# Block attention in a streaming encoder kernel: heads in pairs, another order of the score chain, the block mask as four contraction rows, and splits of half the width

## The chip, the cores and the metric

One core of one Trainium2 chip. The metric is the device time of one execution in microseconds (us), the median of the runs shown; one more execution was profiled. TensorE (PE) multiplies, ScalarE (ACT), VectorE (DVE) and GpSimd (POOL) compute on the side, SyncE (SP) issues the weight transfers.

## The reference, cut to what matters

Two layers of an encoder run over 512 prompt frames and 32 sample frames (T = 544 columns). Each layer projects x, runs three branches A (latent attention), B (a gated recurrence) and C (a gated MLP), merges them with three sigmoid gates and ends with a SwiGLU block. The change touches branch A over the prompt frames:

```
s = (einsum('bqhr,bkr->bhqk', q_lat, ckv) + einsum('bqhd,bkd->bhqk', q_rope, krope)) * MLA_SCALE
mask = (k_pos[None, :] // 64) <= (q_pos[:, None] // 64)
p = softmax(where(mask, s, -1e30))                      # 8 heads, 512 x 512
o_lat = einsum('bhqk,bkr->bqhr', p, ckv)
y_a = einsum('bshr,rhv->bshv', o_lat, w_uv) @ w_pa
m = sig(gA) * y_a + sig(gB) * (B @ w_pb) + sig(gC) * (C @ w_pc);  x = LN(alpha * x + m @ w_o)
```

## The kernel before

**Big products.** Activations lie with features on partitions and the 544 columns in two halves of 272. Every float32 weight and activation is split into a rounded high part and a low part, and a product is three matmuls: high x high, low x high, high x low (`wide`, L482). Weights come in units of up to 128 x 1024 values: SP loads them into one of four `raw` slots, ScalarE copies the high part to `whi` (`next_hi`, `hi_part`), VectorE subtracts to get `wlo` (`next_lo`, `lo_part`), each in two buffers. A unit's split on ScalarE waits until the unit before the last one is used. Results go to two PSUM tiles `acc` in turn (`tile`); smaller products go to four PSUM banks in turn (`group`), and the user of a bank waits until its last reader is through.

**Gate-B stage** (units U_MB to U_MA). The order of all engines is written out in `merge_b_order`. Per row r of 4: the gate unit of column block 2r (8 parts of one contraction block, six matmuls each), the B product w_pb (4 parts), the same for column block 2r + 1, with the next pair of heads in between (`head_pair`: two q products and one k product, whose results ScalarE and VectorE turn into `qp` and `kp`; this is called a turn below). After each of the 24 parts of a row one slot of small steps is threaded in. Row r handles heads 2r and 2r + 1, each with four query blocks of 128 (index e = 4h + c). For one e: `scores` (q x k over c + 1 key blocks, 96 contraction rows, plus a bf16 product of 1 and -1e30 that masks a corner of the last block, L713 and L714), the row maximum on VectorE (`maxima`), the exponential on ScalarE (`exps`), the division on VectorE (`normalise`), transpositions of the probabilities (`probs_to_rows`, L720), the copy to SBUF on VectorE (`rows`), the value product with 64 output rows (`attend`, L728), and its copy on ScalarE (`heads_out`).

**Gate-A merge** (units U_MA, then U_PA). After the gate A units, with the sample frames' attention between them, eight units of w_pa are multiplied (4 contraction blocks each, so 512 of the 1024 columns are used, though all 1024 are split). For each, VectorE does two merging operations (`ga`, `m`), the low part of m (`ml`) and the split of the next unit; POOL, which scales x for the residual, runs beside it.

**POOL's queue** issues the small transfers: state in and out, then the caches (`ctm`, `krc`) once the B branch's `ybl` is written.

Of the kernel before, what the change touches and what calls it, by code (L numbers as in the profile page):

```python
# [24 lines left out]
BF16 = mybir.dt.bfloat16  # L25
U8 = mybir.dt.uint8
ALU = mybir.AluOpType
# [3 lines left out]
P = 128  # L31
# [48 lines left out]

def merge_b_order():

    order, n = [("pair", U_MB, 0), ("w_uk", 0)], U_MB + 1
    for r in range(4):
        b = 8 * r
        S, T_, V = (lambda i, name=name: (name, b + i) for name in ("scores", "rows", "values"))
        small = [[S(0)], [S(1)], [("latent_q", r)], [T_(0)], [S(2)], [T_(1), V(0)],
                 [S(3)], [T_(2)], [V(1)], [S(4)], [T_(3)], [V(2)], [S(5)], [T_(4)], [V(3)],  # L90
                 [S(6), T_(5)], [V(4)], [S(7)], [T_(6)], [V(5)],
                 [T_(7)], [V(6)], [V(7)], [("w_uk", r + 1)] if r < 3 else []]
        at_ = 0
        while at_ < len(small):
            pair, c, part = unit_mb(n)
            if pair is not None:
                order.append(("pair", n, pair))
            else:
                parts = 4 if part else 8
                order.append(("unit", n))  # L100
                for k in range(parts):
                    order.append(("part", n, k))
                    if k == parts - 1:
                        order.append(("done", n, c, part))
                    order += small[at_]
                    at_ += 1
            n += 1
    return order


def host_constants():

    i = np.arange(P)
    ident = np.eye(P, dtype=np.float32)
    upper = (i[:, None] <= i[None, :]).astype(np.float32)
    mq = np.zeros((P, P), np.float32)
    mk = np.zeros((P, P), np.float32)
    mq[0, :64] = 1.0
    mk[0, 64:] = MASKED
# [7 lines left out]
    consts = np.concatenate([ident, upper, mq, mk, rot, late], 1).astype(np.float32)  # L127
# [3 lines left out]
    return np.ascontiguousarray(consts), np.ascontiguousarray(masks.astype(np.float32))  # L131
# [8 lines left out]
def program(nc, A, OUT, ctx):  # L140
# [8 lines left out]
    cst = sb("cst", [P, 4 * P + T + 1])  # L149
# [7 lines left out]
    mqk = sb("mqk", [P, 2, P], BF16)  # L157
    mq, mk = mqk[:, 0, :], mqk[:, 1, :]
    rot, late = cst[:, 4 * P:4 * P + T], cst[:, 4 * P + T:4 * P + T + 1]
# [51 lines left out]
    pr, pT = at_off("pr", 87040, [P, 2, NP]), at_off("pT", 91136, [P, 2, NP])  # L211
# [29 lines left out]
    for s in range(RAW):  # L241
        PER[f"load{s}"] = count[s] - (16 if s == 0 else 0)
    PER.update({
        "tile_free0": 0, "tile_free1": 0, "group_ready": 216,
        "group_free0": 54, "group_free1": 54, "group_free2": 54, "group_free3": 54,
# [17 lines left out]
        "v_out": 16,  # L263
# [25 lines left out]
    DMA_SEMS = {"load0", "load1", "load2", "load3", "vec_load", "cm_load", "s_load", "s_out", "ktm_out",  # L289
# [22 lines left out]
    def flat_view(t):  # L312

        return acc[t % 2][:, 0:T].rearrange("p (b c) -> p b c", b=2)

# [130 lines left out]
    def _(pe):  # L446
# [258 lines left out]
        def scores(layer, e):  # L705

            h, c = divmod(e, 4)
            j, nk = h % 2, (c + 1) * P
            g = group(f"s{e}", layer)
            if e % 8 == 0:  # L710
                pe.wait_ge(*tile_freed(f"k{h // 2}", layer))
                pe.wait_ge(*at("ql_rope", layer, h + 2))
            pe.matmul(g[:, 0:nk], qp[0:QD, j, c * P:(c + 1) * P], kp[0:QD, j, 0:nk], start=True, stop=False)  # L713
            pe.matmul(g[:, nk - P:nk], mq, mk, start=False, stop=True).then_inc(*inc("group_ready"))  # L714

        def probs_to_rows(layer, e):
            g = group(f"t{e}", layer)
            pe.wait_ge(*at("a_prob", layer, e + 1))
            for k in range(e % 4 + 1):
                last = pe.transpose(g[:, k * P:(k + 1) * P], pr[:, e % 2, k * P:(k + 1) * P], ident)  # L720
            last.then_inc(*inc("group_ready"))

        def attend(layer, e):
            h, c = divmod(e, 4)
# [276 lines left out]
    def _(act):  # L1001
# [121 lines left out]
        with act.Fori(0, DEPTH) as l:  # L1123
# [140 lines left out]
            def exps(e):  # L1264

                nk = (e % 4 + 1) * P
                act.wait_ge(*at("a_bias", l, e + 1))
                if e >= 2:
                    act.wait_ge(*group_ready(f"t{e - 2}", l))
                act.activation(pr[:, e % 2, 0:nk], gbank(f"s{e}")[:, 0:nk], ACT.Exp, bias=small[:, 52 + e % 2:53 + e % 2],  # L1270
                               scale=SCALE, accum_out=small[:, 54 + e % 2:55 + e % 2]).then_inc(*group_free(f"s{e}"))

            def heads_out(e):
                h, c = divmod(e, 4)
                act.wait_ge(*group_ready(f"a{e}", l))
                copy(att[64 * (h % 2):64 * (h % 2) + 64, h // 2, c * P:(c + 1) * P], gbank(f"a{e}")[0:DV, 0:P]).then_inc(*group_free(f"a{e}"))
# [47 lines left out]
            def cached_keys(part):  # L1324
                for c in range(4 * part, 4 * part + 4):
                    act.wait_ge(*group_ready(f"cT{c}", l))
                    if c == 0:
                        act.wait_ge(*group_ready("a31", l))
# [36 lines left out]
            for c in range(KD):  # L1365
# [6 lines left out]
                if c < 2:  # L1372
                    cached_keys(c)
                    if c == 1:
                        act.wait_ge(*group_freed("a31", l))
# [56 lines left out]
    def _(dve):  # L1432
# [13 lines left out]
        def next_lo(l, n):  # L1446
# [11 lines left out]
            elif U_MB <= n < U_MA:  # L1458
# [3 lines left out]
                else:  # L1462
# [7 lines left out]
                       ALU.subtract).then_inc(*inc("w_lo"))  # L1470
            elif U_DN <= n < UNITS:
# [131 lines left out]
        dve.tensor_copy(mqk[:, :, :], cst[:, 2 * P:4 * P].rearrange("p (s c) -> p s c", s=2))  # L1603

        with dve.Fori(0, DEPTH) as l:
# [248 lines left out]
            def maxima(e):  # L1854
                nk = (e % 4 + 1) * P
# [5 lines left out]
                if e >= 2:  # L1861
                    dve.wait_ge(*group_freed(f"s{e - 2}", l))
                dve.tensor_scalar(small[:, 52 + e % 2:53 + e % 2], small[:, 50 + e % 2:51 + e % 2], -SCALE, None, ALU.mult).then_inc(*inc("a_bias"))  # L1863

            def normalise(e):
                nk = (e % 4 + 1) * P
# [3 lines left out]
                dve.reciprocal(small[:, 64 + e % 2:65 + e % 2], small[:, 54 + e % 2:55 + e % 2]).then_inc(*inc("a_inv"))  # L1870
                dve.wait_ge(*at("a_inv", l, e + 1))
                dve.tensor_scalar(pr[:, e % 2, 0:nk], pr[:, e % 2, 0:nk], small[:, 64 + e % 2:65 + e % 2], None, ALU.mult).then_inc(*inc("a_prob"))

            def rows(e):
                nk = (e % 4 + 1) * P
                dve.wait_ge(*group_ready(f"t{e}", l))
                if e >= 2:
                    dve.wait_ge(*group_ready(f"a{e - 2}", l))
                dve.tensor_copy(pT[:, e % 2, 0:nk], gbank(f"t{e}")[:, 0:nk]).then_inc(*group_free(f"t{e}"))

            for step, *arg in merge_b_order():
# [46 lines left out]
            dve.wait_ge(*group_ready("a31", l))  # L1928
# [91 lines left out]
    def _(pool):  # L2020
# [31 lines left out]
        with pool.Fori(0, DEPTH) as l:  # L2052
# [23 lines left out]

            pool.wait_ge(*at("s_out", l, 32))
# [53 lines left out]
```

## Time and profile before

| | us |
|---|---|
| median of 3 runs | 2239.34 |
| lowest, highest | 2234.68, 2240.44 |
| the profiled execution | 2230.64 |
| its span, first to last instruction | 2229.0 |
| granted TensorE clock, mean | 0.979 of full speed |
| TensorE, VectorE, ScalarE, POOL busy in the span | 2125.9, 1055.8, 743.9, 176.8 |

An instruction's row in a timeline has its start (us from the span's start), its length, engine, line, operation, the tiles written and read, shapes and count; in brackets the idle time of the engine before it and what ended it. Matmuls overlap in the array, so their own lengths add up to more than the time they take; starts tell more. A float32 matmul of attention shows as two instructions.

### The profile page before, as it was taken

Reading aid. Unit: us, or ns where it says so; the run is one execution under the profiler, and the core shown is the slowest. Engines: PE = TensorE matmul, PEld = TensorE weight load, DVE = VectorE, ACT = ScalarE, POOL = GpSimd, SP = SyncE. Lnnn points to the kernel's source line nnn. Section 1 sums busy time; section 2 is a strip of 40 time slices with the busy share of each in tenths; the row PEclk is TensorE's granted clock in tenths of the full one; section 3 lists DMA queues with packets and bytes.
Section 4 is the critical chain, followed back from the end, with each engine's and each line's share of the span. In section 5 each row is a group of like instructions: output and inputs, shape, how many; then the busy total and the mean of one; then the engine's idle time right before and its main releaser. Section 6 shows DMA issues by size and latency. Waiting matters only on the chain.

```text
span 2229.0 us, 41131 instructions
## 1 busy us (share of the span) xinstructions
PE 2125.9 (95%) x15934; PEld 2028.4 (91%) x15934; DVE 1055.8 (47%) x1611; ACT 743.9 (33%) x1177; POOL 176.8 (8%) x139
## 2 busy tenths in 40 slices
PE   7999999999998999999899999999999989999995
PEld 5999998888897999999889999988888989999995
DVE  5435536664267333332444354466625553333226
ACT  4322134434324433321233211443333243333113
POOL 1000001000054100000010000000003250000002
PEclk9999999999998999999999999999999989999997
DMA  5232213122131232232233222121212222332331
GB/s 162 78 81 57 63 38 96 50 54 58 34 104 53 85 94 85 85 88 86 70 91 87 72 58 55 49 84 50 57 44 74 69 76 85 88 88 85 86 88 41
DMA packets 287642, 164.19 MB, mean 74 GB/s; under 512 B 8472, under 2 KB 279040, under 8 KB 287488
## 3 DMA queue, kind: packets, MB, share of 16 engines
q1 hardware_dynamic: 284096, 152.59, 24.4%
q0 software_dynamic: 2912, 8.39, 1.2%
q8 instruction: 100, 1.64, 0.3%
q10 hardware_dynamic: 480, 1.13, 0.2%
q14 instruction: 54, 0.44, 0.1%
HBM read 157.42 MB, written 4.66 MB: 73 GB/s over the span
## 4 chain that ended last, share of the span: by engine, by line
PE 87%; DVE 8%; issue 3%; ACT 1%; DMA 0%; DVEq 0%; ACTq 0%
PE acc L482 68%; PE bank L502 4%; PE bank L576 3%; PE bank L728 2%; DVE y L1434 2%; PE bank L713 1%; DVE wlo L1434 1%; PE acc L502 1%; PE bank L720 1%; DVE qp L1434 1%; DVE ml L1434 1%; PE bank L779 1%; PE bank L761 1%; DVE xl L1533 1%; PE acc L618 1%
## 5 line engine op out<-in xcount | busy, mean ns | idle before, releaser
L482 PE MATMUL acc<-xh,whi 128*128 128x272 f32 x2848 | 607.1, 294 | 13.2 <-DVE xl L1533 5.9
L482 PE MATMUL acc<-xh,wlo 128*128 128x272 f32 x2848 | 591.3, 289 | 0.0
L482 PE MATMUL acc<-xl,whi 128*128 128x272 f32 x2848 | 589.2, 288 | 0.0
L1434 DVE TENSOR_TENSOR wlo<-raw,whi 128x1024 fp32r<-128x1024 f32 (+6 forms) x341 | 370.4, 1088 | 323.6 <-ACT whi L1003 322.3
L482 PEld LDWEIGHTS acc<-xh,whi 128*128 128x128 f32 x2848 | 447.8, 189 | 31.3 <-issue 20.1
L1003 ACT ACTIVATE whi<-raw 128x1024 fp32r<-128x1024 f32 (+6 forms) x341 | 318.7, 935 | 428.9 <-PE acc L482 369.5
L482 PEld LDWEIGHTS acc<-xl,whi 128*128 128x128 f32 x2848 | 449.3, 189 | 0.0
L482 PEld LDWEIGHTS acc<-xh,wlo 128*128 128x128 f32 x2848 | 446.8, 190 | 0.0
L1434 DVE TENSOR_TENSOR gs<-gs,acc 128x544 f32<-128x544 f32 x88 | 63.5, 721 | 234.7 <-PE acc L482 143.5
L482 PE MATMUL acc<-hh,whi 128*128 128x272 f32 x704 | 145.7, 288 | 0.0
L482 PE MATMUL acc<-hl,whi 128*128 128x272 f32 x704 | 145.3, 288 | 0.0
L482 PE MATMUL acc<-hh,wlo 128*128 128x272 f32 x704 | 144.9, 287 | 0.0
L482 PEld LDWEIGHTS acc<-hh,whi 128*128 128x128 f32 x704 | 110.4, 189 | 0.2
L482 PEld LDWEIGHTS acc<-hl,whi 128*128 128x128 f32 x704 | 110.5, 188 | 0.0
L482 PEld LDWEIGHTS acc<-hh,wlo 128*128 128x128 f32 x704 | 110.2, 188 | 0.0
L1003 ACT ACTIVATE hh<-gs 128x544 f32 x44 | 29.0, 658 | 237.9 <-DVE gs L1434 237.9
L1434 DVE TENSOR_TENSOR y<-y,acc 128x544 f32<-128x544 f32 x96 | 64.9, 715 | 86.7 <-PE acc L482 82.9
L2034 POOL TENSOR_TENSOR y<-xh,xl 128x544 f32<-128x544 f32 x32 | 52.6, 1643 | 475.4 <-DVE ml L1434 475.4
L2046 POOL TENSOR_TENSOR sq<-sq 128x544 f32<-128x544 f32 x12 | 16.3, 1357 | 792.3 <-ACT sq L1074 790.9
L1270 ACT ACTIVATE pr<-bank,small 128x128 f32<-128x128 f32 (+1 forms) x64 | 33.8, 527 | 120.4 <-DVE small L1863 100.6
L576 PEld LDWEIGHTS bank<-Q,K 128*128 128x128 f32 x608 | 69.4, 192 | 0.0
L576 PE MATMUL bank<-Q,K 128*128 128x64 f32 (+3 forms) x608 | 69.1, 271 | 0.0
(322 smaller groups left out, 2829.5 us busy)
## 6 DMA issues: line engine op xcount, KB each, us to landing
raw<-in_w_in_dram SPq DMA_DIRECT2D x105, 512.0 KB, 3.8
raw<-in_w_up_dram SPq DMA_DIRECT2D x88, 512.0 KB, 3.8
raw<-in_w_down_dram SPq DMA_DIRECT2D x32, 512.0 KB, 3.7
raw<-in_w_o_dram SPq DMA_DIRECT2D x16, 512.0 KB, 3.7
raw<-in_w_down_dram SPq DMA_DIRECT2D x16, 384.0 KB, 3.4
raw<-in_w_pc_dram SPq DMA_DIRECT2D x16, 256.0 KB, 2.8
raw<-in_w_pb_dram SPq DMA_DIRECT2D x16, 256.0 KB, 2.8
raw<-in_w_pa_dram SPq DMA_DIRECT2D x16, 256.0 KB, 2.8
```

The source lines that it names most:

```text
L482: last = pe.matmul(dst[:, b * 512:b * 512 + HALF], w[:, c:c + P], x[:, k0 + a, b * HALF:(b + 1) * HALF], start=start and a == 0 and q == 0 ...
L502: last = pe.matmul(dsts[c][:, 0:512], x[:, k, t0:t0 + P], w[:, a * 512:(a + 1) * 512], start=k == 0 and q == 0, stop=k == KD - 1 and q == 2)
L576: last = pe.matmul(out, K[:, h, t0:t0 + P], q, start=True, stop=True)
L618: return pe.transpose(dst[:, col:col + w], small[P - w:P, r:r + 1].broadcast_to([w, P]), ident[P - w:P, P - w:P])
L713: pe.matmul(g[:, 0:nk], qp[0:QD, j, c * P:(c + 1) * P], kp[0:QD, j, 0:nk], start=True, stop=False)
L720: last = pe.transpose(g[:, k * P:(k + 1) * P], pr[:, e % 2, k * P:(k + 1) * P], ident)
L728: last = pe.matmul(g[0:DV, 0:P], vtm[:, k, h * DV:(h + 1) * DV], pT[:, e % 2, k * P:(k + 1) * P], start=k == 0, stop=k == c)
L761: pe.matmul(g[:, 0:n], qlat[:, k, e * P:(e + 1) * P], ckvT[:, k, ks], start=k == 0, stop=False)
L1003: return act.activation(dst, src, ACT.Copy)
L1270: act.activation(pr[:, e % 2, 0:nk], gbank(f"s{e}")[:, 0:nk], ACT.Exp, bias=small[:, 52 + e % 2:53 + e % 2], scale=SCALE, accum_out=small[ ...
L1434: return dve.tensor_tensor(out, a, b, op)
L2034: pool.tensor_tensor(y[:, k, :], f32(xh[:, k, :]), f32(xl[:, k, :]), ALU.add).then_inc(*inc("res_a"))
```

## The change

- Query block and head change places in the order: e now runs over the blocks, both heads of a pair next to each other (`head_chunk`).
- The slots: scores of a row at 0, 1, 3, 5, 8, 11, 14, 17 (in the last row 0, 1, 3, 5, 7, 9, 11, 13), the division four slots later as a step of its own, transposition and copy six slots later, the value product of a pair of heads at 10, 14, 20 and, past the turn into the next row, 27 (last row 10, 14, 18, 22). Probabilities and their transposed copies get four buffers instead of two.
- `attend` does both heads of a pair in one visit: head 2r writes PSUM partitions 0 to 63, head 2r + 1 partitions 64 to 127 of one bank, in turn for each key block. ScalarE copies 128 partitions at once, so 32 copies instead of 64.
- The bf16 mask product goes; rows 96 to 99 of `qp` and `kp` hold ones and -1e30 for the four blocks, so the score product contracts over 100 rows. POOL loads these rows once a layer with four transfers, after the last reader of that memory; the first score of a layer waits for them. The constants in `cst` shrink accordingly.
- The w_pa units are split over 512 columns instead of 1024 on ScalarE and VectorE.

```diff
+SCORES_AT = [(0, 1, 3, 5, 8, 11, 14, 17)] * 3 + [(0, 1, 3, 5, 7, 9, 11, 13)]
+VALUES_AT = [(10, 14, 20, 27)] * 3 + [(10, 14, 18, 22)]
...
-        small = [[S(0)], [S(1)], [("latent_q", r)], [T_(0)], [S(2)], [T_(1), V(0)],
-                 [S(3)], [T_(2)], [V(1)], [S(4)], [T_(3)], [V(2)], [S(5)], [T_(4)], [V(3)],
-                 [S(6), T_(5)], [V(4)], [S(7)], [T_(6)], [V(5)],
-                 [T_(7)], [V(6)], [V(7)], [("w_uk", r + 1)] if r < 3 else []]
+        for i in range(8):
+            first = SCORES_AT[r][i]
+            small[first + 4].append(("norm", 8 * r + i))
+            small[first].append(("scores", 8 * r + i))
+            small[first + 6].append(("rows", 8 * r + i))
...
+def head_chunk(e):
+    return 2 * (e // 8) + e % 2, e % 8 // 2
...
-            pe.matmul(g[:, 0:nk], qp[0:QD, j, c * P:(c + 1) * P], kp[0:QD, j, 0:nk], start=True, stop=False)
-            pe.matmul(g[:, nk - P:nk], mq, mk, start=False, stop=True).then_inc(*inc("group_ready"))
+                if e == 0:
+                    pe.wait_ge(*at("mask_rows", layer, 64))
+            pe.matmul(g[:, 0:nk], qp[0:QD + 4, j, c * P:(c + 1) * P], kp[0:QD + 4, j, 0:nk], start=True,
+                      stop=True).then_inc(*inc("group_ready"))
...
-        def attend(layer, e):
-            h, c = divmod(e, 4)
-            g = group(f"a{e}", layer)
-            pe.wait_ge(*group_freed(f"t{e}", layer))
+        def attend(layer, p):
+            r, c = divmod(p, 4)
+            g = group(f"a{p}", layer)
+            for j in range(2):
+                pe.wait_ge(*group_freed(f"t{2 * p + j}", layer))
             for k in range(c + 1):
-                last = pe.matmul(g[0:DV, 0:P], vtm[:, k, h * DV:(h + 1) * DV], pT[:, e % 2, k * P:(k + 1) * P],
-                                 start=k == 0, stop=k == c)
+                for j in range(2):
+                    h = 2 * r + j
+                    last = pe.matmul(g[DV * j:DV * j + DV, 0:P], vtm[:, k, h * DV:(h + 1) * DV],
+                                     prob_rows(2 * p + j, NP)[:, k * P:(k + 1) * P], start=k == 0, stop=k == c)
...
+            elif U_PA <= n < U_WO:
+                hi_part(l, n, width=4 * P)
...
+            elif U_PA <= n < U_WO:
+                lo_part(l, n, width=4 * P)
...
                 elif step == "scores":
                     maxima(*arg)
-                    if arg[0] % 8 < 2:
-                        normalise(*arg)
+                elif step == "norm":
+                    normalise(*arg)
                 elif step == "rows":
                     rows(*arg)
-                    if 0 < arg[0] % 8 < 7:
-                        normalise(arg[0] + 1)
...
+            pool.wait_ge(*at("h_og", l, 5))
+            pool.wait_ge(*group_ready("hn4", l))
+            passed(pool, "pool")
+            for j in range(2):
+                pool.dma_start(qp[96:100, j, :], A["mask_rows"][0]).then_inc(S_("mask_rows"), 16)
+                pool.dma_start(kp[96:100, j, :], A["mask_rows"][1]).then_inc(S_("mask_rows"), 16)
```

## Rows read from the trace of the kernel before

**Rows 1.** The page: busy time of the engines, and the chain by engine.

```profile
PE 2125.9 (95%) x15934; PEld 2028.4 (91%) x15934; DVE 1055.8 (47%) x1611; ACT 743.9 (33%) x1177; POOL 176.8 (8%) x139
...
PE 87%; DVE 8%; issue 3%; ACT 1%; DMA 0%; DVEq 0%; ACTq 0%
```

**Rows 2.** Table by stretches: length, busy time (instructions) of each engine, clock, DMA.

```profile
366.00:531.00 165.00, 159.42 (x1126) 137.70 (x1125) 106.03 (x250) 65.75 (x172) 4.36 (x6) 1.00 0.23 63
603.00:633.00 30.00, 26.00 (x196) 24.86 (x197) 26.53 (x30) 12.30 (x15) 16.86 (x9) 1.00 0.34 97
```

**Rows 3.** Waits of TensorE, 366 to 531 us: total, times, longest.

```profile
PE acc L482 <- DVE tmp L1434: 4.7, 6, 1.3
PE bank L720 <- DVE pr L1872: 0.6, 1, 0.6
```

**Rows 4.** Groups by shape: the value products' instructions; busy us, mean ns.

```profile
L728 PE MATMUL bank<-pT,vtm 128*64 128x128 f32 x320 | 48.6, 283 | 0.0
```

**Rows 5.** Timeline of TensorE: a score visit of 256 columns with its mask.

```profile
371.09 0.60 PE L713 MATMUL bank<-kp,qp 96*128 96x256 f32 x2
371.53 0.22 PE L714 MATMUL bank<-mqk 128*128 128x128 bf16 x1
...
371.89 0.41 PE L482 MATMUL acc<-xl,whi 128*128 128x272 f32 x2
```

**Rows 6.** Timeline of TensorE: transpositions, then a value visit of two blocks.

```profile
380.84 0.49 PE L720 MATMUL bank<-cst,pr 128*128 128x128 f32 x3
...
381.42 0.42 PE L482 MATMUL acc<-ybl,whi 128*128 128x272 f32 x2
381.67 0.41 PE L482 MATMUL acc<-ybh,wlo 128*128 128x272 f32 x2
382.01 0.65 PE L728 MATMUL bank<-pT,vtm 128*64 128x128 f32 x4
...
382.96 0.28 PE L482 MATMUL acc<-ybl,whi 128*128 128x272 f32 x1
```

**Rows 7.** Timeline of TensorE: products of the sample frames' heads.

```profile
601.05 1.12 PE L789 MATMUL bank<-olat,uvr 128*64 128x32 f32 x16
```

**Rows 8.** Timeline of TensorE around a turn: value visit before, product after.

```profile
397.50 0.65 PE L728 MATMUL bank<-pT,vtm 128*64 128x128 f32 x4
...
404.28 0.50 PE L482 MATMUL acc<-ybh,whi 128*128 128x272 f32 x2 [1.01 <-DVE tmp L1434]
```

**Rows 9.** Timeline of VectorE: the turn's first operation, a split of 512 columns.

```profile
399.21 0.69 DVE L1434 TENSOR_TENSOR wlo<-raw,whi 128x512 fp32r<-128x512 f32 x1 [1.01 <-ACT whi L1003]
```

**Rows 10.** Waits of TensorE, 600 to 645 us.

```profile
PE acc L482 <- DVE wlo L1434: 4.0, 6, 0.9
```

**Rows 11.** Timeline of TensorE: first pairs of two w_pa units.

```profile
624.36 0.52 PE L482 MATMUL acc<-yah,whi 128*128 128x272 f32 x2 [0.79 <-DVE wlo L1434]
...
628.30 0.52 PE L482 MATMUL acc<-yah,whi 128*128 128x272 f32 x2 [0.68 <-DVE wlo L1434]
```

**Rows 12.** Timeline of VectorE: one round of the w_pa stage.

```profile
624.15 0.71 DVE L1966 SCALAR_TENSOR_TENSOR ga<-ga,acc 128x544 f32<-128x544 f32 x1
624.89 1.14 DVE L1969 SCALAR_TENSOR_TENSOR m<-ga,m 128x544 f32<-128x544 f32 x1
625.95 1.16 DVE L1434 TENSOR_TENSOR ml<-m,mh 128x544 fp32r<-128x544 f32 x1
627.03 1.21 DVE L1434 TENSOR_TENSOR wlo<-raw,whi 128x1024 fp32r<-128x1024 f32 x1
```

**Rows 13.** Timeline of TensorE: the last recurrence sums (`hn4`), and the first score.

```profile
357.79 1.02 PE L626 MATMUL bank<-ones,K 128*128 128x1 f32 x8 [0.30 <-PE bank L892]
...
369.90 0.49 PE L713 MATMUL bank<-kp,qp 96*128 96x128 f32 x2
```

**Rows 14.** Timeline of POOL: the issue of a small transfer.

```profile
377.12 0.53 POOL L2088 DMA_DIRECT2D out_kr_s_dram<-krtm  x1
```

**Rows 15.** DMA issues: queue, count, size, median us from issue to landing.

```profile
vecs<-in_ln_g_dram POOLq DMA_DIRECT2D x4, 4.0 KB, 2.5
```

More of the change, by code:

```diff
@@ L86, in merge_b_order @@
     for r in range(4):
-        b = 8 * r
-        S, T_, V = (lambda i, name=name: (name, b + i) for name in ("scores", "rows", "values"))
-        small = [[S(0)], [S(1)], [("latent_q", r)], [T_(0)], [S(2)], [T_(1), V(0)],
-                 [S(3)], [T_(2)], [V(1)], [S(4)], [T_(3)], [V(2)], [S(5)], [T_(4)], [V(3)],
-                 [S(6), T_(5)], [V(4)], [S(7)], [T_(6)], [V(5)],
-                 [T_(7)], [V(6)], [V(7)], [("w_uk", r + 1)] if r < 3 else []]
+        small = [[] for _ in range(24)]
+        for i in range(8):
[3 more added lines that the diff above has]
+            small[first + 6].append(("rows", 8 * r + i))
+        for c in range(4):
+            if VALUES_AT[r][c] < 24:
+                small[VALUES_AT[r][c]].append(("values", 4 * r + c))
+        if r > 0:
+            small[VALUES_AT[r - 1][3] - 24].append(("values", 4 * r - 1))
+        small[2].append(("latent_q", r))
+        if r < 3:
+            small[23].append(("w_uk", r + 1))
         at_ = 0
@@ L115, in host_constants @@
     upper = (i[:, None] <= i[None, :]).astype(np.float32)
[L116 to L119, printed above, removed]
+    rows = np.zeros((2, 4, T), np.float32)
+    for c in range(4):
+        rows[0, c, c * P:c * P + 64] = 1.0
+        rows[1, c, c * P + 64:(c + 1) * P] = MASKED
     pos = np.concatenate([np.arange(NP), PAST + np.arange(NS)]).astype(np.float32)
@@ L126, in host_constants @@
     late = (i >= 96).astype(np.float32)[:, None]
-    consts = np.concatenate([ident, upper, mq, mk, rot, late], 1).astype(np.float32)
+    consts = np.concatenate([ident, upper, rot, late], 1).astype(np.float32)
     masks = np.stack([((i[:, None] // (2 * m)) == (i[None, :] // (2 * m)))
                       & ((i[:, None] // m) % 2 == 0) & ((i[None, :] // m) % 2 == 1) for m in LEVELS], 1)
-    return np.ascontiguousarray(consts), np.ascontiguousarray(masks.astype(np.float32))
+    return np.ascontiguousarray(consts), np.ascontiguousarray(masks.astype(np.float32)), rows
 def build(nc, A, OUT):
@@ L148, in program @@
     wlo = [sb(f"wlo{i}", [P, SLOT], F32R) for i in range(2)]
-    cst = sb("cst", [P, 4 * P + T + 1])
+    cst = sb("cst", [P, 2 * P + T + 1])
     levelmask = sb("levelmask", [P, len(LEVELS), P], U8)
@@ L156, in program @@
     ident, upper = cst[:, 0:P], cst[:, P:2 * P]
-    mqk = sb("mqk", [P, 2, P], BF16)
-    mq, mk = mqk[:, 0, :], mqk[:, 1, :]
-    rot, late = cst[:, 4 * P:4 * P + T], cst[:, 4 * P + T:4 * P + T + 1]
+    rot, late = cst[:, 2 * P:2 * P + T], cst[:, 2 * P + T:2 * P + T + 1]
     ones_d, ones_kv, ones_v, ones_7 = ones[:, 0, :], ones[:, 1, :], ones[:, 2, :], ones[:, 3, :]
@@ L210, in program @@
     qp, kp = at_off("qp", 51712, [P, 2, T]), at_off("kp", 60416, [P, 2, T])
-    pr, pT = at_off("pr", 87040, [P, 2, NP]), at_off("pT", 91136, [P, 2, NP])
+    pra, prb = at_off("pra", 87040, [P, 2, NP]), at_off("prb", 105472, [P, 2, NP])
+    pta, ptb = at_off("pta", 91136, [P, 2, NP]), at_off("ptb", 56064, [P, 2, NP])
     ktm, krtm = at_off("ktm", 64768, [P, 4, KVR]), at_off("krtm", 68864, [P, 5, ROPE])
@@ L262, in program @@
         "up_sig": KF, "h_hi": KF, "h_lo": KF,
-        "v_out": 16,
+        "v_out": 16, "mask_rows": 16 * 4,
     })
@@ L314, in flat_view, with prob, prob_rows @@
         return acc[t % 2][:, 0:T].rearrange("p (b c) -> p b c", b=2)
+    def prob(e, nk):
+        return (pra, prb)[e // 2 % 2][:, e % 2, 0:nk]
+    def prob_rows(e, nk):
+        return (pta, ptb)[e // 2 % 2][:, e % 2, 0:nk]
     def two(ap):
@@ L705, in scores @@
         def scores(layer, e):
-            h, c = divmod(e, 4)
+            h, c = head_chunk(e)
             j, nk = h % 2, (c + 1) * P
@@ L718, in probs_to_rows @@
             pe.wait_ge(*at("a_prob", layer, e + 1))
-            for k in range(e % 4 + 1):
-                last = pe.transpose(g[:, k * P:(k + 1) * P], pr[:, e % 2, k * P:(k + 1) * P], ident)
+            nk = (head_chunk(e)[1] + 1) * P
+            for k in range(0, nk, P):
+                last = pe.transpose(g[:, k:k + P], prob(e, nk)[:, k:k + P], ident)
             last.then_inc(*inc("group_ready"))
-        def attend(layer, e):
-            h, c = divmod(e, 4)
-            g = group(f"a{e}", layer)
-            pe.wait_ge(*group_freed(f"t{e}", layer))
+        def attend(layer, p):
[3 more added lines that the diff above has]
+                pe.wait_ge(*group_freed(f"t{2 * p + j}", layer))
             for k in range(c + 1):
-                last = pe.matmul(g[0:DV, 0:P], vtm[:, k, h * DV:(h + 1) * DV], pT[:, e % 2, k * P:(k + 1) * P],
-                                 start=k == 0, stop=k == c)
+                for j in range(2):
+                    h = 2 * r + j
+                    last = pe.matmul(g[DV * j:DV * j + DV, 0:P], vtm[:, k, h * DV:(h + 1) * DV],
+                                     prob_rows(2 * p + j, NP)[:, k * P:(k + 1) * P], start=k == 0, stop=k == c)
             last.then_inc(*inc("group_ready"))
@@ L1264, in exps, with heads_out @@
             def exps(e):
-                nk = (e % 4 + 1) * P
+                nk = (head_chunk(e)[1] + 1) * P
                 act.wait_ge(*at("a_bias", l, e + 1))
[L1268 to L1276, printed above, removed]
+                if e >= 4:
+                    act.wait_ge(*group_ready(f"t{e - 4}", l))
+                act.activation(prob(e, nk), gbank(f"s{e}")[:, 0:nk], ACT.Exp, bias=small[:, 36 + e % 4:37 + e % 4],
+                               scale=SCALE, accum_out=small[:, 32 + e % 4:33 + e % 4]).then_inc(*group_free(f"s{e}"))
+            def heads_out(p):
+                r, c = divmod(p, 4)
+                act.wait_ge(*group_ready(f"a{p}", l))
+                copy(att[:, r, c * P:(c + 1) * P], gbank(f"a{p}")[:, 0:P]).then_inc(*group_free(f"a{p}"))
             for step, *arg in merge_b_order():
@@ L1374, in _ @@
                     if c == 1:
[L1375 removed]
+                        act.wait_ge(*group_freed("a15", l))
                         copy(yah[:, :, 0:NP], att[:, :, 0:NP]).then_inc(*inc("ya_hi"))
@@ L1854, in maxima @@
             def maxima(e):
-                nk = (e % 4 + 1) * P
+                nk = (head_chunk(e)[1] + 1) * P
                 dve.wait_ge(*group_ready(f"s{e}", l))
@@ L1860, in maxima @@
                 dve.wait_ge(*at("a_max", l, e + 1))
-                if e >= 2:
-                    dve.wait_ge(*group_freed(f"s{e - 2}", l))
-                dve.tensor_scalar(small[:, 52 + e % 2:53 + e % 2], small[:, 50 + e % 2:51 + e % 2], -SCALE, None, ALU.mult).then_inc(*inc("a_bias"))
+                if e >= 4:
+                    dve.wait_ge(*group_freed(f"s{e - 4}", l))
+                dve.tensor_scalar(small[:, 36 + e % 4:37 + e % 4], small[:, 50 + e % 2:51 + e % 2], -SCALE, None, ALU.mult).then_inc(*inc("a_bias"))
             def normalise(e):
-                nk = (e % 4 + 1) * P
+                nk = (head_chunk(e)[1] + 1) * P
                 dve.wait_ge(*group_freed(f"s{e}", l))
@@ L1869, in normalise @@
                     dve.wait_ge(*at("a_prob", l, e - 1))
-                dve.reciprocal(small[:, 64 + e % 2:65 + e % 2], small[:, 54 + e % 2:55 + e % 2]).then_inc(*inc("a_inv"))
+                dve.reciprocal(small[:, 64 + e % 2:65 + e % 2], small[:, 32 + e % 4:33 + e % 4]).then_inc(*inc("a_inv"))
                 dve.wait_ge(*at("a_inv", l, e + 1))
-                dve.tensor_scalar(pr[:, e % 2, 0:nk], pr[:, e % 2, 0:nk], small[:, 64 + e % 2:65 + e % 2], None, ALU.mult).then_inc(*inc("a_prob"))
+                dve.tensor_scalar(prob(e, nk), prob(e, nk), small[:, 64 + e % 2:65 + e % 2], None, ALU.mult).then_inc(*inc("a_prob"))
             def rows(e):
-                nk = (e % 4 + 1) * P
+                nk = (head_chunk(e)[1] + 1) * P
                 dve.wait_ge(*group_ready(f"t{e}", l))
-                if e >= 2:
-                    dve.wait_ge(*group_ready(f"a{e - 2}", l))
-                dve.tensor_copy(pT[:, e % 2, 0:nk], gbank(f"t{e}")[:, 0:nk]).then_inc(*group_free(f"t{e}"))
+                if e >= 4:
+                    dve.wait_ge(*group_ready(f"a{e // 2 - 2}", l))
+                dve.tensor_copy(prob_rows(e, nk), gbank(f"t{e}")[:, 0:nk]).then_inc(*group_free(f"t{e}"))
             for step, *arg in merge_b_order():
@@ L2121 @@
     given = {name: _np.ascontiguousarray(inputs[name]) for name in _INS}
-    given["consts"], given["masks"] = host_constants()
+    given["consts"], given["masks"], given["mask_rows"] = host_constants()
     for name, a in given.items():
```

11 lines of the change are left out of this document (5 added, 6 removed).

## The prediction

> **What bounds the kernel now.** I read the page first: TensorE is busy for 95% of the span and carries 87% of the chain that ended last [rows 1]. So a change pays only where it shortens TensorE's own stream or a wait of that stream. Next the table by stretches, for the two stages that the diff touches. In the gate-B stage (366 to 531 us, and its twin in layer 1), where attention is threaded between big products, VectorE is busy 106 of 165 us and ScalarE 66, so neither limits as a whole; in the gate-A merge (603 to 633 us) VectorE is busy 26.5 of 30 us and TensorE 26.0 [rows 2]. The waits of TensorE then say what it lost in gate-B: 4.7 us in six waits around the turns of the head pairs and 0.6 us at one transposition [rows 3]. What attention costs there is therefore TensorE's time, not waiting: the old score chain is almost fully hidden already, and re-timing it has little to win. The rest is read from TensorE's timeline, one insertion at a time.
>
> **How an insertion is priced.** In the big products a pair of matmuls starts every 0.25 us (381.42 to 381.67) [rows 6]. After an insertion the first pair's start is stamped too early, so I take the second pair's start less 0.25 us as the moment at which the insertion is over.
>
> **Mask products, -7.3 us.** A 256-column score visit starts at 371.09; the second pair after it starts at 371.89, so it lasts 0.55 us. Its own two instructions last to 371.53, 0.44 us, so the mask adds 0.11 to 0.12 us [rows 5]. There are 64 of them (8 heads, 4 query blocks, 2 layers); 64 x 0.115 = 7.3 us. The four mask rows lengthen the contraction from 96 to 100 rows and add no column, so I cost them at nothing. Bounds: no trace shows the score product without its mask. A visit of three transpositions, with nothing behind it, has no fixed part at all (380.84 to 381.42 - 0.25: 0.33 us for three) [rows 6], so the whole 0.12 us could go; if half of it were the return to the big products, 3.7 us go. I take 7.3 us, by the transpositions' row, which is the nearest.
>
> **Value products, fewer visits, -11.2 us.** A visit of two key blocks (four instructions) runs from the pair at 381.67 to the second pair at 382.96: 1.29 - 0.50 = 0.79 us [rows 6]. A block streams 128 columns, as each half of the score visit does in 0.22 us (0.44 for 256 [rows 5]), so two instructions of 0.11 us; 0.79 - 0.44 = 0.35 us is then the price of entering and leaving the 64-column shape. The transpositions do without it. Before there are 64 visits, after it 32 with two heads each: 32 x 0.35 = 11.2 us. This part needs nothing but the count.
>
> **Value products, two heads side by side, 0 to -17.6 us.** The 320 instructions [rows 4] stay 320, or 160 products, but now they alternate between two output halves. One after the other, a key block of both heads costs 2 x 0.22 = 0.44 us. If the halves stream at the same time it costs no less than 0.22 us, or what four weight loads cost. The nearest row for those is the visit of sixteen instructions with 64-column weights and only 32 moving columns: 1.12 us [rows 7], of which the last one's own is at least 0.22 (so short the mask's instruction is [rows 5]), so 0.06 us each; four make 0.24 us. There are 10 x 4 x 2 = 80 such steps: 80 x 0.20 = 16.0 us at 0.24, 17.6 us at 0.22, 0 us in series. No row shows two halves at once, as every visit of before uses one. I take 16.0 us: the array pays 0.35 us to be put into another shape for 64 columns, loads at half of the 0.11 us spacing leave room for a second stream, and nothing in the rows makes the second half wait.
> The Trainium skill ("TensorE: Matmul & The Clock Gate", Part 3, Measured speedup) gives 2.38 for three column tiles; as an estimate 1.59 for two, by which this term would be 13 us and the sum -32 us. No run here shows it yet.
>
> **Re-timed chain, -1.3 us.** The wait of the first transposition, 0.6 us a layer [rows 3], goes, since normalisation now comes four slots behind its score and the transposition six. The other 62 show no wait now. What else moves: VectorE's copies, maxima and scalings keep their number; ScalarE's output copies halve. The one stall that I expect is late work after a turn: the second half of the last head pair's rows now waits behind the merge of the B product on VectorE, but its reader comes four slots later, some 4 us. I price it at nothing; if that cover is gone it is under 1 us in each of six rows.
>
> **Turn of the head pairs, +4.7 us.** Before, the last slot ahead of a turn holds a value visit (397.50), and after the turn the next product waits until 404.28 for VectorE's rope product; VectorE starts its part at 399.21 when ScalarE has split the weights [rows 8, 9]. That chain starts from the end of the gate product, not from the value visit, so the visit lay in its shade. In the new order this slot is empty: its 0.78 us moves elsewhere and the turn stays as late. Six turns: 4.7 us given back of the sums above; at best ScalarE starts 0.3 us sooner each time and it is 2.9 us.
>
> **Half-width splits, -3.6 us.** The w_pa units hold 512 columns, and split 1024. TensorE waits 4.0 us a layer for the split in this stage [rows 10]; a unit starts every 3.94 us there (624.36 to 628.30) where 12 pairs need 3.0 [rows 11]. VectorE's round is 0.71 + 1.14 + 1.16 + 1.21 us less overlaps, back to back [rows 12]. A 512-column split takes 0.69 us [rows 9], so the round falls by 0.5 us to about 3.45, still over 3.0: VectorE stays the bound. Four rounds gain 0.45 each; the last split of the stage, that of the first w_o unit, stays whole. 1.8 us a layer, 3.6 in all; bounds 2 and 7 (all of the wait).
>
> **Mask rows by DMA, 0.** Four small transfers per layer on POOL's queue, behind the products at 357.79 (through about 359). POOL issues one in 0.53 us [rows 14]; a 4 KB one lands in 2.5 us [rows 15]: all landed at about 364, and the first score starts at 369.90 [rows 13]. Behind them on POOL stands the cache load, which now waits for something far later. Without this cover each microsecond late costs one, twice. The smaller constants and one VectorE copy less in the prologue lie under other waits: nothing.
>
> **Sum.** -7.3 - 11.2 - 16.0 - 1.3 + 4.7 - 3.6 = -34.7 us against the profiled execution's 2230.64 us: 2195.9. That execution lies 0.4% under the median of the runs, 2239.34, which is what I forecast from: 2204.6, so 2205 us.
>
> **Rivals.**
> *In series.* The halves do not stream at once. For it: the value products of before go at 0.11 us an instruction like any full-width product, and no row shows better. Against it: nothing makes them wait. Then the sum is -18.7 us: 2221 us.
> The same page of the Trainium skill (The mechanism) says that weight loads overlap running matmuls only when the row group differs, which two column halves do not; by that rule this rival would hold. Today's trace differs for one tile, where loads hide behind the stream (0.11 us an instruction, and a load alone takes 0.06).
> *Changing halves costs.* If going from one half to the other costs what half of entering and leaving costs, 0.17 us, the 160 changes take 27 us and the kernel ends slower, at 2239.3 - 18.7 + 27.2 = 2248 us. From 0.117 us a change on nothing is won. Against it: both halves have the same shape, and the 0.35 us are paid where the shape changes.
> *The longer chain waits.* Transpositions of row ends or banks held longer stall TensorE. For it: VectorE is busy 64% of the stage and has bursts of 3 us at a turn. Against it: four to six slots of 0.75 us. At 0.2 us for each of 64 transpositions 13 us go: 2218 us with both halves at once, 2234 in series.
>
> **Chances.** Both halves at once 0.58 (2198 to 2212), in series 0.28 (2213 to 2226), waiting chain 0.10, costly changes 0.04. The range 2195 to 2226 runs from all upper bounds together (-7.3 - 11.2 - 17.6 - 1.3 + 2.9 - 7 = -41.5 us, with 3 us for the scatter of the runs) to the series case with half of the mask and the lower bound of the splits (-13.5 us). A measurement of this kernel tells about 0.3%, 7 us, from no change: slower than that only the costly changes (0.04) and little else; within it the waiting chain in series and the tail of the series case, 0.06; faster 0.90.
>
> **What would show it.** After the change: 32 value visits, whose instructions start about 0.06 us apart instead of 0.11, a three-block visit at about 1.07 us (1.67 in series); score visits of 0.22 us for each 128 columns with nothing behind; the turn's wait about 2 us instead of 1.3; the w_pa units 3.4 to 3.5 us apart; no wait for the mask rows. Wrong would be: spacing still 0.11 us, new waits of TensorE for VectorE's scalings or for banks, or a longer turn.

## The result, and the profile after

The changed kernel takes 2231.07 us (median of 20 runs) against 2235.76 us before: ratio 0.9978, 95% interval 0.9969 to 0.9987. That is 5 us less, not 35, and outside the range of the forecast. The profiled execution took 2230.4 us from its first to its last instruction.

The page of the changed kernel, busy time and the chain by engine, beside [rows 1]:

```profile
PE 2107.3 (94%) x15870; PEld 2016.6 (90%) x15870; DVE 1041.8 (47%) x1610; ACT 727.5 (33%) x1145; POOL 176.9 (8%) x147
...
PE 85%; DVE 9%; issue 4%; ACT 2%; DMA 0%; DVEq 0%; ACTq 0%
```

TensorE's busy time fell by 18.6 us and the span did not: TensorE now waits. Its waits from 364 to 534 us (gate-B in layer 0), beside [rows 3]:

```profile
PE bank L746 <- DVE pra L1904: 9.9, 5, 3.3
PE acc L505 <- DVE tmp L1465: 6.8, 8, 1.3
```

L746 is the transposition of the probabilities. The wait for VectorE's division was 0.6 us, once; it is now 9.9 us a layer, 9.5 of it in three waits of 3.1 to 3.3 us. The first of them in TensorE's timeline:

```profile
388.12 0.41 PE L505 MATMUL acc<-xh,wlo 128*128 128x272 f32 x2
391.79 0.90 PE L746 MATMUL bank<-cst,pra 128*128 128x128 f32 x3 [3.26 <-DVE pra L1904]
392.48 1.91 PE L738 MATMUL bank<-kp,qp 100*128 100x512 f32 x2
394.32 1.12 PE L757 MATMUL bank<-ptb,vtm 128*64 128x128 f32 x8
395.38 0.82 PE L505 MATMUL acc<-xh,whi 128*128 128x272 f32 x2
```

This is slot 14, the transposition for the fifth of the row's eight e (the third query block of the pair's first head). It waits 3.3 us, and what follows is slow too: a 512-column score that elsewhere shows 1.02 us takes 1.91. The table by stretches has the reason in the column of the clock (the seventh figure):

```profile
384.00:392.00 8.00, 4.74 (x34) 4.01 (x34) 5.12 (x16) 2.82 (x10) 0.00 (x0) 0.96 0.22 71
392.00:396.00 4.00, 4.00 (x16) 2.16 (x16) 1.99 (x5) 0.58 (x1) 0.00 (x0) 0.50 0.54 135
396.00:400.00 4.00, 4.00 (x23) 3.70 (x22) 0.48 (x1) 0.37 (x3) 0.00 (x0) 0.73 0.00 0
```

Behind the wait the granted clock stands at 0.50, the 1.2 GHz level, until about 398 us, in a stage that before had 1.00 throughout [rows 2]. Behind the other two waits it stands at 0.50 from about 436 to 439 and from 477 to 480 us. Who holds the division up is seen on VectorE:

```profile
385.44 0.72 DVE L1946 SCALAR_TENSOR_TENSOR gs<-gs,acc 128x544 f32<-128x544 f32 x1 [0.30 <-PE acc L505]
386.20 0.73 DVE L1949 SCALAR_TENSOR_TENSOR m<-gs,m 128x544 f32<-128x544 f32 x1
...
387.17 0.55 DVE L1891 TENSOR_REDUCE small<-bank 128x1 f32<-128x384 f32 x1
387.75 0.15 DVE L1895 TENSOR_SCALAR small<-small 128x1 f32<-128x1 f32 x1
390.04 0.56 DVE L1465 TENSOR_TENSOR wlo<-raw,whi 128x384 fp32r<-128x384 f32 x1 [2.13 <-ACT whi L1032]
...
391.12 0.16 DVE L1902 RECIPROCAL small<-small 128x1 f32<-128x1 f32 x1
391.31 0.42 DVE L1904 TENSOR_SCALAR pra<-pra,small 128x384 f32<-128x384 f32 x1
```

and on ScalarE:

```profile
388.02 0.58 ACT L1301 ACTIVATE pra<-bank,small 128x384 f32<-128x384 f32 x1 [2.76 <-DVE small L1895]
...
388.59 0.51 ACT L1032 ACTIVATE whi<-raw 128x384 fp32r<-128x384 f32 x1
...
389.60 0.40 ACT L1032 ACTIVATE whi<-raw 128x256 fp32r<-128x256 f32 x1
```

Read backwards: the division (391.31) stands on VectorE behind the split of the next head pair's weights (390.04), as that unit's split is issued at the head of slot 12 and the division later in the same slot. The split waits 2.13 us for ScalarE's high parts (388.59 to 390.0). ScalarE was free from 385.3, but ahead of these parts stands the sixth exponential (388.02), of slot 11, which waits for the sixth maximum (387.17), which stands on VectorE behind the merge of the B product (385.44, 386.20). Each engine was idle in its turn: ScalarE from 385.3 to 388.0, VectorE from 387.9 to 390.0, TensorE from 388.5 to 391.8. The division itself had had its input since 385.1.

The transposition is in order on TensorE, so everything behind it stood as well. The Trainium skill ("TensorE: Matmul & The Clock Gate", Part 1, on engine queue depths) says that ScalarE and VectorE run their queues strictly in order; the trace agrees, a division ready at 385.1 ran at 391.1.

What the forecast had priced went well. A score visit of 256 columns, then a value visit of one block of both heads (TensorE's timeline):

```profile
376.65 0.60 PE L738 MATMUL bank<-kp,qp 100*128 100x256 f32 x2
...
377.34 0.41 PE L505 MATMUL acc<-xl,whi 128*128 128x272 f32 x2
...
383.59 0.41 PE L505 MATMUL acc<-ybh,wlo 128*128 128x272 f32 x2
383.94 0.44 PE L757 MATMUL bank<-pta,vtm 128*64 128x128 f32 x4
...
384.66 0.42 PE L505 MATMUL acc<-ybl,whi 128*128 128x272 f32 x2
```

The score takes 377.34 - 0.25 - 376.65 = 0.44 us where it was 0.55 with its mask [rows 5]. The value visit takes 384.66 - 383.59 - 0.50 = 0.57 us: 0.35 for entering and leaving and 0.22 for both heads together. The halves stream at once.

The turn, from the pair's first product to the next unit's (beside [rows 8]), and two w_pa units (beside [rows 11]), TensorE:

```profile
401.69 0.41 PE L505 MATMUL acc<-cqh,whi 128*128 128x272 f32 x2
...
408.28 0.49 PE L505 MATMUL acc<-ybh,whi 128*128 128x272 f32 x2 [1.00 <-DVE tmp L1465]
...
622.70 0.52 PE L505 MATMUL acc<-yah,whi 128*128 128x272 f32 x2
...
626.26 0.52 PE L505 MATMUL acc<-yah,whi 128*128 128x272 f32 x2 [0.27 <-DVE wlo L1465]
```

Before, from 397.50 to 404.28, the turn took 6.78 us with a value visit of 0.79 us inside; without it 6.59. The w_pa units come 3.56 us apart instead of 3.94.

### The profile page after: what moved, and what is told of

Its sections match the earlier page's. It is cut to its first block, busy times and chain, and to the rows that moved or that the text cites. A ratio compares the mean times of both kernels' runs of the same rounds, so it can differ in the third digit from the quotient of the medians.

```text
span 2230.4 us, 40898 instructions
## 1 busy us (share of the span) xinstructions
PE 2107.3 (94%) x15870; PEld 2016.6 (90%) x15870; DVE 1041.8 (47%) x1610; ACT 727.5 (33%) x1145; POOL 176.9 (8%) x147
## 4 chain that ended last, share of the span: by engine, by line
PE 85%; DVE 9%; issue 4%; ACT 2%; DMA 0%; DVEq 0%; ACTq 0%
PE acc L505 67%; PE bank L525 4%; PE bank L599 3%; DVE y L1465 2%; PE bank L738 1%; PE bank L757 1%; PE acc L525 1%; DVE wlo L1465 1%; PE bank L746 1%; PE bank L808 1%; DVE ml L1465 1%; PE bank L790 1%; ACT whi L1032 1%; DVE qp L1465 1%; PE bank L921 1%
## 5 line engine op out<-in xcount | busy, mean ns | idle before, releaser
L1465 DVE TENSOR_TENSOR wlo<-raw,whi 128x1024 fp32r<-128x1024 f32 (+6 forms) x341 | 361.7, 1063 | 341.3 <-ACT whi L1032 339.9
L505 PEld LDWEIGHTS acc<-xh,whi 128*128 128x128 f32 x2848 | 453.6, 191 | 28.1 <-issue 16.0
L1032 ACT ACTIVATE whi<-raw 128x1024 fp32r<-128x1024 f32 (+6 forms) x341 | 311.7, 914 | 437.1 <-PE acc L505 374.9
L2076 POOL TENSOR_TENSOR sq<-sq 128x544 f32<-128x544 f32 x12 | 16.3, 1359 | 792.5 <-ACT sq L1105 791.1
L1753 DVE COPY_PREDICATED AT<-levelmask,bank 128x256 f32<-128x256 uint8 x56 | 29.2, 521 | 78.0 <-PE bank L599 76.0
```

Of the source, the lines that this page charges most:

```text
L505: last = pe.matmul(dst[:, b * 512:b * 512 + HALF], w[:, c:c + P], x[:, k0 + a, b * HALF:(b + 1) * HALF], start=start and a == 0 and q == 0 ...
L1032: return act.activation(dst, src, ACT.Copy)
L1465: return dve.tensor_tensor(out, a, b, op)
L1753: dve.copy_predicated(dst, mask, g3).then_inc(*group_free(name))
```

## The experiments

Gate-B is measured below by two starts on TensorE in each profile: the first product of head pair 0 and the first transposition of the sample frames' cache. Layers 0 and 1 agree within 0.12 us in each kernel, so this length tells kernels apart that the times, which scatter by 0.2%, do not. Each ratio is to runs of the kernel before that were taken beside the kernel, so ratios compare better than medians.

| kernel | gate-B, layer 0, us | median, us | ratio to before, 95% interval |
|---|---|---|---|
| before | 168.6 | 2234 to 2236 | 1 |
| the change | 169.6 | 2231.1 | 0.9978, 0.9969 to 0.9987 |
| fifth division at slot 11 | 156.7 | 2204.9 | 0.9868, 0.9847 to 0.9889 |
| sixth score at slot 12 | 154.8 | 2202.8 | 0.9860, 0.9840 to 0.9879 |
| both | 153.3 | 2202.9 | 0.9851, 0.9833 to 0.9868 |
| idle products in the wait | 163.7 | 2224.8 | 0.9953, 0.9938 to 0.9968 |
| splits alone | 168.6 | 2232.4 | 0.9986, 0.9975 to 0.9997 |
| both, one head after the other | 156.3 | 2204.0 | 0.9867, 0.9852 to 0.9882 |
| both, value visit ahead of the turn | 153.3 | 2199.8 | 0.9854, 0.9838 to 0.9871 |
| before, no mask | 165.6 | 2226.2 | 0.9971, 0.9958 to 0.9983 |
| both, one output half | 160.8 | 2216.0 | 0.9918, 0.9899 to 0.9937 |
| both, shorter turn | 151.9 | 2193.5 | 0.9815, 0.9801 to 0.9828 |

**Three ways out of the queue.** The place of a step in the written order moves:

```diff
-            small[first + 4].append(("norm", 8 * r + i))
+            small[first + (3 if r < 3 and i == 4 else 4)].append(("norm", 8 * r + i))
```

> The change with one step moved: in rows 0 to 2 the fifth division goes from slot 12 to slot 11, ahead of VectorE's split of the next pair's weights. Theory A (a queue: the division stands on VectorE behind that split, which waits for ScalarE's split, which stands behind the sixth exponential, which waits for the sixth maximum behind the merge of the B product): the six waits of about 3.3 us at the fifth transposition go, with them the stretches at half the clock in this stage; at most 1.1 us a row is left at the sixth transposition; about 2204 us, 26 to 33 us under the change as it is. Theory B (VectorE or the longer chain is too slow as a whole): the wait moves to the next transposition with its size, 2226 to 2232 us.

```diff
-SCORES_AT = [(0, 1, 3, 5, 8, 11, 14, 17)] * 3 + [(0, 1, 3, 5, 7, 9, 11, 13)]
+SCORES_AT = [(0, 1, 3, 5, 8, 12, 14, 17)] * 3 + [(0, 1, 3, 5, 7, 9, 11, 13)]
```

With this edit, here and in every kernel with both moves, the value product also drops its wait for the earlier of a pair's two transpositions where both lie in one bank; the later one could not be written before that bank was free, so the dropped wait had already been met.

> The change with the sixth score of rows 0 to 2 at slot 12 instead of 11 (its division at 16, its transposition at 18); the fifth division stays behind the split. Where both transpositions of a pair use one bank the value product waits for the later one alone. Theory A: ScalarE now splits the pair's weights before the sixth exponential, so the split on VectorE ends 2 to 3 us sooner and the fifth transposition waits 0.3 to 0.7 us instead of 3.3; no half clock; 2199 to 2206 us. Theory B: the waits stay near 3 us, about 2230 us.

> Both moves together: fifth division at slot 11, sixth score at slot 12. Theory A: no wait of TensorE for a division in rows 0 to 2, the sum of the forecast comes out: 2198 to 2204 us. Theory B: waits of 2 to 3 us somewhere in each row, 2222 to 2232 us.

Waits of TensorE from 360 to 520 us; the fifth division earlier:

```profile
PE bank L746 <- DVE pra L1904: 2.9, 5, 0.9
```

The sixth score later:

```profile
PE bank L746 <- DVE pra L1905: 1.2, 5, 0.4
```

Both:

```profile
PE bank L746 <- DVE pra L1905: 0.4, 2, 0.2
```

9.9 us became 2.9, 1.2 and 0.4, and the times are 29 to 33 us under the kernel before. In all three the clock stands at 1.00 throughout the stage. Theory B (VectorE too slow as a whole) is out: no work was removed, VectorE runs 254 instructions in the stage of the change (107.5 us busy) and of both moves (106.8). The second edit does not touch the fifth division. It only lets ScalarE split the pair's weights ahead of the sixth exponential, and the division that was queued behind the split comes in time. In the first a wait of up to 0.9 us is left one transposition later, as expected: moved ahead, the division delays the sixth maximum, and the split still stands in the way of the sixth division.

**What of the loss is the clock.** Ahead of the wait, into the bank that the transposition is about to write:

```diff
             g = group(f"t{e}", layer)
+            if e % 8 == 4 and e < 24:
+                for _ in range(26):
+                    pe.matmul(g[:, 0:240], xh[:, 0, 0:P], xh[:, 0, 0:240], start=True, stop=True)
             pe.wait_ge(*at("a_prob", layer, e + 1))
```

> The change with 26 idle products (240 columns, into the bank that the fifth transposition is about to write) ahead of the fifth transposition's wait in rows 0 to 2: TensorE has work of 2.9 us during the wait, the wait itself stays. If the half clock follows from the wait (theory A): no stretch at 1.2 GHz in this stage, about 13 us gained, 2217 to 2221 us. If the half clock comes from the two-head value products or the order itself (theory C): the clock still falls, 2229 to 2235 us.

TensorE's timeline of that kernel:

```profile
387.30 3.07 PE L745 MATMUL bank<-xh 128*128 128x240 f32 x26
390.71 0.55 PE L749 MATMUL bank<-cst,pra 128*128 128x128 f32 x3 [0.35 <-DVE pra L1907]
391.10 1.02 PE L738 MATMUL bank<-kp,qp 100*128 100x512 f32 x2
```

Its gate-B stage in the table by stretches:

```profile
363.30:527.03 163.73, 155.47 (x1194) 138.55 (x1191) 107.59 (x254) 62.91 (x160) 4.42 (x6) 1.00 0.24 64
```

The same stage of the change:

```profile
364.37:533.96 169.59, 152.60 (x1116) 134.06 (x1115) 107.51 (x254) 62.90 (x160) 4.42 (x6) 0.96 0.23 61
```

The transposition comes as late as before (390.7 against 391.8, in a profile that is 1.1 us earlier throughout), but the clock stays at 1.00, the 512-column score takes 1.02 us again, and the stage is 5.9 us shorter with 78 more products. So of the 16.3 us a layer between the change and both moves, 9.5 are the three waits (9.9 less 0.4 that stay) and 5.9 the half clock behind them; 0.9 is left over. The time fell by about 6 us, half of the 12 that the two stages show. The execution with the profile was the fastest of five, and the time follows the mean granted clock (2218.4 us at 0.977, 2223 to 2225 at 0.975, 2228.0 at 0.973): the others spent more time at half clock. Where they did is not shown, as only one was profiled.

**The terms by themselves.** One part of the change alone, in the kernel before (`hi_part` with the first line, `lo_part` with the same):

```diff
+            elif U_PA <= n < U_WO:
+                hi_part(l, n, width=4 * P)
```

> The kernel before with the half-width splits of the w_pa units alone. The profile of the changed kernel has this stage 2.3 us shorter in each layer: 4.6 us under the kernel before, ratio 0.998. If those 2.3 us came from something else in the change (the order, another phase of the stage), nothing: ratio 1.000.

The w_pa stage took 26.7 us instead of 29.0 in both layers, with the gate-B stage untouched; the time fell by 3.1 us (0.7 to 5.6).

```diff
-            pe.matmul(g[:, 0:nk], qp[0:QD, j, c * P:(c + 1) * P], kp[0:QD, j, 0:nk], start=True, stop=False)
-            pe.matmul(g[:, nk - P:nk], mq, mk, start=False, stop=True).then_inc(*inc("group_ready"))
+            pe.matmul(g[:, 0:nk], qp[0:QD, j, c * P:(c + 1) * P], kp[0:QD, j, 0:nk], start=True, stop=True).then_inc(*inc("group_ready"))
```

> The kernel before without the mask product (the block mask is left out of the prompt's attention). If the mask's price is what the visits show, 64 x 0.115 us: 7.3 us under the kernel before, ratio 0.9967. If half of it stays as the return to the big products: 3.7 us, ratio 0.998.

0.9971 is 6.5 us (3.8 to 9.4); the stage is 3.1 us shorter in each layer. So 6.2 us of the visits' full price of 7.3 appear in the two stages, where 3.7 would have if half of it stayed; where the last 1.1 us went is not shown.

For the halves, two edits on the kernel with both moves. First the loops over heads and blocks change places, so that one head's blocks all come first:

```diff
-            for k in range(c + 1):
-                for j in range(2):
+            for j in range(2):
+                for k in range(c + 1):
```

> The kernel with both moved steps (fifth division, sixth score), but the value visit does all blocks of one head and then all of the other, so that only the seam can overlap. If the halves side by side are worth 0.22 us a step, 80 steps less the seams (32 x 0.11): 14 us more than with the heads in alternation, 2215 to 2219 us, and instructions 0.11 us apart within a head. If pairing the visits alone did it, 2202 to 2205 us.

Then, on top of that, both heads write the same half, and ScalarE copies it in two pieces instead of one:

```diff
-                    last = pe.matmul(g[DV * j:DV * j + DV, 0:P], vtm[:, k, h * DV:(h + 1) * DV],
+                    last = pe.matmul(g[0:DV, j * P:(j + 1) * P], vtm[:, k, h * DV:(h + 1) * DV],
```

> The kernel with both moved steps, and both heads of a value visit in the same output half (partitions 0 to 63, side by side in columns, one head after the other), with two copies on ScalarE instead of one. The visits stay paired; only the two halves at once are gone. If those are worth 0.22 us in each of 80 steps: 17.6 us more than with both moved steps, 2218 to 2222 us, a four-block visit of 2.1 us instead of 1.22. If the visit's cost were its entry and exit alone: 2202 to 2206 us.

A visit of four blocks with the heads in alternation (both moves), TensorE:

```profile
508.52 1.09 PE L758 MATMUL bank<-ptb,vtm 128*64 128x128 f32 x16
```

One head after the other:

```profile
510.82 1.58 PE L758 MATMUL bank<-ptb,vtm 128*64 128x128 f32 x16
```

Both in one half:

```profile
515.25 1.96 PE L758 MATMUL bank<-ptb,vtm 128*64 128x128 f32 x16
```

In one half the stage is 7.5 us longer in each layer, 15.0 us in all, and the time 15 us (2234 x (0.9918 - 0.9851)): the halves at once are worth about what the forecast took, 16.0. TensorE has no new wait in that stage that the two copies could have caused. My expectation of the other kernel was wrong: heads in turn cost 3.0 us a layer, not 7. Products of the second head start well before the first head's are through, not only at the seam: in the single records of the visit shown, the second head's first product starts at 511.32, the last three of the first head's eight at 511.42 to 511.64, and meanwhile an instruction starts every 0.05 us instead of every 0.11.

**The turn.** The third value visit goes ahead of it:

```diff
-VALUES_AT = [(10, 14, 20, 27)] * 3 + [(10, 14, 18, 22)]
+VALUES_AT = [(10, 14, 19, 27)] * 3 + [(10, 14, 18, 22)]
```

> The kernel with both moved steps, and the third value product of rows 0 to 2 one slot earlier, the last slot ahead of the turn. If the turn's end hangs on the end of the gate product (as forecast), the visit of 1.0 us goes into its shade: 6 x 0.7 to 1.0 us, so 4 to 6 us less, 2197 to 2199 us. If it hangs on ScalarE, whose copy of the values then stands ahead of its split, nothing is won: 2202 to 2204 us.

Nothing won: 0.9854 against 0.9851, stage 153.3 us in both. ScalarE copies the values ahead of its split (at 393.84 and 394.01), and the turn takes 6.9 to 7.0 us with the visit of 1.0 us inside instead of 6.4 to 6.5 without. Behind it a transposition waits 0.2 us for its division; the rest of what the visit should have saved was not traced. Then the turn's own work on VectorE in another order:

```diff
-                    next_lo(l, n + 1)
                     if pair > 0:
                         dve.wait_ge(*group_ready(f"s{8 * pair - 1}", l))
                         dve.wait_ge(*group_ready(f"ql{pair - 1}", l))
+                    for j in range(2):
+                        dve.tensor_copy(kp[64:96, j, :], krT[64:96, :])
+                    next_lo(l, n + 1)
```

with the copies to `qrs` behind both heads' rope products instead of between them.

> The kernel with both moved steps, and in a turn VectorE copies the rope rows of both keys ahead of its split, while it waits for ScalarE, and the sample frames' columns behind both heads' rope products, so that nothing but these stands between the heads. If the turn ends with VectorE's rope products (as the waits say), the second head's tile comes free 0.5 us sooner in 8 turns: 4 us less than with both moved steps, about 2198 us, waits of TensorE for the rope product down from 13 to about 9 us. If another engine sets the turn: no change, 2202 to 2204 us.

Waits of TensorE from 360 to 520 us in that kernel; 6.5 us with both moves alone:

```profile
PE acc L505 <- DVE tmp L1466: 5.0, 8, 1.0
```

The stage is 1.4 us shorter in each layer, 2.8 in all; the time fell by 8 us (0.9815 against 0.9851, whose intervals do not meet), of which the profile explains these 2.8. The mean granted clock of its executions is 0.978 against 0.976 with both moves alone. As an estimate, 0.002 of 2200 us is 9 us less at half clock, worth some 4 us; why it is less is not shown. At 2193.5 us this is the fastest kernel of the study, 41 us under the one before.

## Why the prediction was wrong

- **What bounds the kernel:** right. TensorE's own time in gate-B could be shortened, and with the queue mended nearly the whole gain appears.
- **Mask, visits, halves:** right in mechanism, and close in size. The mask gave 6.2 us in the stages (6.5 in the time) against 7.3, the halves 15.0 against 16.0. No run changes the number of visits alone. But the kernel with one output half, whose visits are paired without the halves at once, has a stage 7.9 us shorter than before, 15.7 us in both layers; mask (6.2), visits (11.2 as forecast) and the old wait (1), less some 3 given back at the turns, make 15. The Trainium skill ("TensorE: Matmul & The Clock Gate", Part 3, Measured speedup) states 2.38 for three column tiles, from which the forecast worked out 13 us as an estimate for two; the trace has more, 0.22 against 0.44 us a step. The rule of the same page of the Trainium skill (The mechanism) that weight loads overlap running matmuls only when the row group differs, cited beside the rival in series, does not hold here: two halves of one row group ran at once, four loads and four streams in 0.22 us.
- **Re-timed chain, -1.3 us: this step failed.** The 0.6 us at the first transposition did go, but six waits of 3.1 to 3.3 us came, and half clock behind each: some 32 us of stage in both layers (28 us of time by the ratios) instead of a gain of 1.3. I counted slots between score, division and transposition (four and six) as cover, and did not list what stands in VectorE's queue at slot 12. There the unit step, which the diff does not show, puts the split of the head pair's weights ahead of the division, and ScalarE's part of that split stands behind an exponential of slot 11. In the old order the fifth division stood at slot 10, two slots ahead of that split, and the sixth score at slot 12 behind it, so ScalarE's part of the split did not stand behind the sixth exponential (in the trace of before the fifth division runs at 386.07, ScalarE's part from 386.92, the sixth exponential at 390.16). The rival of the waiting chain had the right mechanism in general, a chance of 0.10 and a price of 13 us: it spread 0.2 us over 64 transpositions, where six paid about 5.4 each.
- **Turn, +4.7 us:** right in sign, too large. The value visit was not wholly in the shade: the change's turns are 0.2 to 0.3 us shorter, so of 0.79 us a visit some 0.5 to 0.6 are given back, some 3 of the 4.7 us. With a visit put back ahead of the turn, the turn grew by half of the visit and nothing was won: the shade that this term rests on is partial.
- **Splits, -3.6 us:** 4.6 us in the profile, 3.1 us in the time by itself. Right.
- **Mask rows, 0:** right. POOL issued the last transfer at 363.73, they land in a median of 1.9 us, and the first score started at 372.63 without a wait for them:

```profile
363.73 0.50 POOL L2112 DMA_DIRECT2D kp<-in_mask_rows_dram  x1
```

- **Sum:** with the two moves, in an order that the forecast did not describe, the kernel is 33 us faster (0.9851), against 34.7 forecast. The terms of TensorE's time were sized well in sum, the mask, the halves and the turn each 1 to 2 us too large; what was missing was one wait in each of six rows.

## What to carry to other kernels

A step that is moved in a written order has to be followed in the queue of each engine that runs it: list what stands ahead of it there, steps that the diff leaves alone too, and ask of each what it waits for on the other engines. Slots of slack on TensorE are no cover if a step between them blocks. A sum of saved TensorE time is what can be won; the first thing to look for afterwards is a wait for an engine that is half idle.

## What the hardware showed that was not expected

- Two 64-column output halves stream at once at full speed in alternation (0.22 us a step for both), and still partly at once when eight instructions of one head are written ahead of the other's, whose first then starts before the last of these eight: the four-block visit shows 1.09 us in alternation, 1.58 one after the other, 1.96 in one half.
- Waits of 3.1 to 3.3 us in the midst of dense products were each followed by half the clock, 0.50 (up to about 398 us behind the first), while waits of up to 1.3 us in the same stage of the kernel before left it at 1.00; with products of no use in the wait the clock stayed at 1.00. The 19 us of waiting cost 12 us more in this way, in the two stages of the profiles.
